# A transformer layer with mixture of experts on one core: where the loop of expert items starts, when the residual is added, and in which order the last item ends

## The chip, the cores and the metric

The kernel runs on one core of a Trainium2 chip. The metric is the device time of one execution in microseconds (us), as a median over runs.

## The reference, cut to what matters

One decoder layer over 256 tokens of width 1024 in float32: two mixers, a cross-attention, and at the end a mixture of 32 experts of which each token takes four. Only the experts matter here, with the residual sum around them:

```python
h = h + moe_ffn(rms_norm(h, norm_ffn_g), router_w, router_b, mlp1_w, mlp1_b, mlp2_w, mlp2_b)
...
    def expert_block(args):
        tok, wr, e = args
        hb = xpad[tok] @ mlp1_w[e] + mlp1_b[e]
        yb = clamped_swiglu(hb) @ mlp2_w[e] + mlp2_b[e]
        return yb * wr[:, None].astype(yb.dtype)
...
    y = jax.ops.segment_sum(ys.reshape(R, D), row_tok, num_segments=T + 1)[:T]
```

## The kernel before, in words

The first 350 us compute the mixers, the attention and the router. What follows is a sequence of "items". An item is one expert with up to 64 of its tokens (`SLOTS`), so each expert has one item, and an expert with more than 64 tokens would have more. In this run there are 32 items, numbered `i` from 0 to 31; `i = 2j + par`, and items `2j` and `2j+1` are a pair, since the tokens of two items are gathered together.

**Weights.** An item reads 24,576 floats per partition (12.6 MB): six pieces `c` = 0 to 5 of 2 MB. Pieces 0 to 3 are the first layer (`hidden`, L1010), piece 4 is the first half of the second layer (`second_open`, L1053), piece 5 the other half (L1148, in the last item `second_close`, L1070). They lie in one ring, `sb_ring`, that holds exactly one item. SyncE's queue (`SPq`, L2236) issues the load of piece `c` of the next item as soon as TensorE has used piece `c` of this one (semaphore `piece_used`). Some loads take two pieces at once (4 MB). For items 10 to 20 a quarter of piece 0 and 1 has been put aside in free buffers. In the last item piece 4 comes in two halves (the second is `late_in_0`), piece 5 in a half and two quarters (`late_in_1`, `late_in_2`).

**TensorE's work in an item**, in its order: the bias (L998), `hidden` for the two halves of the expert's width, between them the transposed gates (L1095), the transposes of the activation (`turn_act`, L1038), and the scatter (L986): the product of the selection matrix with the result `yb` of the item before, added in PSUM into the output. The output has 256 rows by 1024 columns in banks 0 to 3: banks 0 and 2 hold the left 512 columns, 1 and 3 the right 512 columns, for the token tiles `tt` 0 and 1. In an odd item the gather of the next pair (L976) follows. VectorE and ScalarE work between these steps: limits and product of the SwiGLU (VectorE L1687 to L1694), the sigmoid and the copies out of PSUM (ScalarE L1731).

**The order of items in the code.** Items 0 and 1 are written out; then TensorE waits for the table of items (`tabled`, made by VectorE in `second_tables`), loads the number of pairs from it into a register (L1158), and a loop over `j` runs two items per turn. After the loop two matmuls with the identity (L1163) add the residual `h` to the right columns (banks 1 and 3); for the left columns VectorE adds it at the end (L1718). Items 30 and 31 are written out again.

**The end of item 31.** The products of piece 5 are split by columns of `yb`: the left 256 (`second_close(i, 0, ...)`, bank 7) and the right 256 (`second_close(i, 1, ...)`, bank 4, by two quarters of K). Each half has its own copy by ScalarE into `yb` (semaphore `y_out`), its own scatter (`last_scatter`, L1086), and its own way out: VectorE adds the residual for the left 512 columns (`out_left`) and SyncE writes them out; ScalarE copies the right 512 (`right_half`, semaphore `out_right`) and issues the write itself (L2065).

Of the kernel before, what the change touches and what calls it, by code (L numbers as in the profile page):

```python
# [21 lines left out]
TT = T // P  # L22
# [9 lines left out]
NE, TOPK = 32, 4  # L32
# [3 lines left out]
ITEMS = NE + EXTRA  # L36
# [59 lines left out]
def build(nc, a, out):  # L96

    ctx = ExitStack()
    with ctx:
# [39 lines left out]
        tabi = sb("tabi", 64, dt=I32)  # L139
# [170 lines left out]
        def _(pe):  # L310
# [765 lines left out]
            def last_scatter(side):  # L1076

                pe.wait_ge(sem("y_out"), last_pair * 2 + 3 + side)
                cols = slice(256 * side, 256 * side + 256)
                if side:  # L1080
                    pe.wait_ge(sem("out_left"), 2)
                    pe.wait_ge(sem("out_right"), 2)
                for tt in range(TT):
                    for o2 in range(2):
                        r = slice(64 * o2, 64 * o2 + 64)
                        mm = pe.matmul(psum[:, 2 * tt + o2, cols], selgT[1][r, tt, :], yb[r, cols],  # L1086
                                       start=False, stop=False, skip_group_check=True)
                    mm.then_inc(sem("scattered"), 1)
# [9 lines left out]
            def item(j, par, first=False, last=False):  # L1098
# [20 lines left out]
                if last and par:  # L1119
# [6 lines left out]
                    last_scatter(0)  # L1126
                    pe.wait_ge(sem("late_in_2"), 16)
                    second_close(i, 1, (1,), bank=4).then_inc(sem("piece_used"), 1)
                    last_scatter(1)
# [26 lines left out]
            item(0, 1)  # L1156
            pe.wait_ge(sem("tabled"), 1)
            last_pair = pe.value_load(tabi[0:1, 0:1], min_val=NE // 2 - 1, max_val=(ITEMS + 1) // 2 - 1)  # L1158
            with pe.Fori(1, last_pair) as j:
                for par in range(2):  # L1160
                    item(j, par)
# [3 lines left out]
            for par in range(2):  # L1165
                item(last_pair, par, last=True)
# [17 lines left out]
        def _(dve):  # L1184
# [439 lines left out]
            def second_tables():  # L1624
# [9 lines left out]

                link(dve.tensor_scalar(it4[:, 0:8], iotas[:, 0:16:2], upto[:, NE - 1:NE], None, ALU.is_le))
# [34 lines left out]
            def item(j, par, first=False, last=False):  # L1670
# [10 lines left out]
                for n in range(2):  # L1681
# [14 lines left out]
                    if n == 0:  # L1696
                        dve.wait_ge(sem("gated_turned"), i + 2)
                        dve.tensor_copy(selgT[par], view(psum[:, 7, 0:256], 0, TT, P)).then_inc(sem("selgT"), 1)
                light(i + 1)
# [22 lines left out]
        def _(act):  # L1722
# [308 lines left out]
            def item(i, last=False):  # L2031
# [17 lines left out]
                if last:  # L2049
                    act.wait_ge(sem("half_used"), 4)  # L2050
                    f(yb[:, 0:256], psum[:, 7, 0:256], ACT.Copy).then_inc(sem("y_out"), 1)
                    for tt in range(TT):
                        right_half(0, tt)
# [19 lines left out]
            for tt in range(TT):  # L2073
                right_half(1, tt)
# [325 lines left out]
```

## Time and profile before

| | us |
|---|---|
| median of 3 runs | 1247.18 |
| lowest and highest | 1246.99, 1249.02 |
| the profiled execution | 1246.46 |
| its span in the trace | 1244.6 |
| TensorE busy | 1209.9 (97%) |
| VectorE, ScalarE, GpSimd busy | 375.1, 191.6, 76.7 |
| read from HBM | 440.75 MB |

The profile is one execution. Times in the rows below are counted from the start of its span; the execution's own time is 1.9 us longer than the span. A float32 matmul stands in the trace as two records, so `x16` is eight matmuls. An idle time in brackets names what ended it.

### The profile page before, as it was taken

The page shows a single profiled execution, that of the slowest core. Times are in us where ns is not written, and L with a number is a line of the kernel's source. Part 1 is how long each engine was busy: PE and PEld are TensorE (multiplying, and loading weights), DVE is VectorE, ACT ScalarE, POOL GpSimd, SP SyncE. Part 2 cuts the span into 40 slices and gives each one's busy share as a digit, 9 for nine tenths or more (in the row PEclk, how much of TensorE's full clock was granted, in tenths as well). Part 3 has the DMA queues.
Part 4 walks back from the last instruction along what each step waited for, and adds up shares of the span by engine and source line. Part 5 has one row for each costly group of instructions (what it writes and reads, how often), then busy time and mean ns, then how long its engine had stood idle before and what let it go on. Part 6 is the DMA issues. An engine that isn't in the chain of part 4 may idle for free.

```text
span 1244.6 us, 19074 instructions
## 1 busy us (share of the span) xinstructions
PE 1209.9 (97%) x7728; PEld 612.5 (49%) x7728; DVE 375.1 (30%) x857; ACT 191.6 (15%) x437; POOL 76.7 (6%) x118
## 2 busy tenths in 40 slices
PE   9999999999999999999899999999999898989998
PEld 8888778888844333333334343443433242433333
DVE  4457795314064121212122122222212121212111
ACT  2332357214110000000000000000000000000001
POOL 7210012010100000000000001000000000000000
PEclk9999999999999999999999999999999999999999
DMA  7333212494789999999999999999999999999997
GB/s 267 135 137 133 103 37 71 150 430 164 310 340 427 427 429 427 435 434 431 430 433 431 433 431 432 431 430 433 431 433 432 431 434 431 432 427 429 429 427 317
DMA packets 28558, 442.46 MB, mean 355 GB/s; under 512 B 3168, under 2 KB 4320, under 8 KB 6240
## 3 DMA queue, kind: packets, MB, share of 16 engines
q1 hardware_dynamic: 27360, 440.23, 84.0%
q10 hardware_dynamic: 1152, 1.57, 0.4%
q8 instruction: 34, 0.56, 0.2%
q14 instruction: 12, 0.10, 0.0%
HBM read 440.75 MB, written 1.05 MB: 355 GB/s over the span
## 4 chain that ended last, share of the span: by engine, by line
PE 74%; DMA 23%; DVE 1%; ACT 1%; issue 1%; ACTq 0%; SPq 0%; DVEq 0%
PE ps L1010 28%; DMA sb_ring<-in_mlp_w 23%; PE ps L332 8%; PE ps L1053 5%; PE ps L1148 5%; PE ps L976 3%; PE ps L986 3%; PE ps L692 2%; PE ps L832 2%; PE ps L783 2%; PE ps L998 2%; PE ps L567 1%; PE ps L1038 1%; PE ps L345 1%; PE ps L433 1%
## 5 line engine op out<-in xcount | busy, mean ns | idle before, releaser
L1010 PE MATMUL ps<-sb_ring,sb_xv 128*64 128x512 f32 x2048 | 456.0, 598 | 24.3 <-DMA sb_ring<-in_mlp_w 24.1
L1010 PEld LDWEIGHTS ps<-sb_ring,sb_xv 128*64 128x64 f32 x2048 | 142.2, 137 | 312.8 <-issue 277.9
L1687 DVE TENSOR_SCALAR sb_early<-ps 128x256 f32<-128x256 f32 x64 | 27.2, 425 | 624.4 <-PE ps L1010 619.0
L1053 PE MATMUL ps<-sb_ring,sb_xv 128*64 128x512 f32 (+1 forms) x528 | 117.1, 586 | 0.3
L1148 PE MATMUL ps<-sb_ring,sb_xv 128*64 128x512 f32 x496 | 111.8, 592 | 0.0
L1731 ACT ACTIVATE sb_early<-sb_early 128x256 f32<-128x256 f32 (+2 forms) x69 | 28.2, 409 | 504.7 <-DVE sb_early L1687 499.5
L1148 PEld LDWEIGHTS ps<-sb_ring,sb_xv 128*64 128x64 f32 x496 | 36.7, 137 | 69.7 <-issue 69.7
L1053 PEld LDWEIGHTS ps<-sb_ring,sb_xv 128*64 128x64 f32 x528 | 36.0, 137 | 58.8 <-issue 56.1
L1731 ACT ACTIVATE sb_early<-ps 128x512 f32<-128x512 f32 (+2 forms) x39 | 21.2, 543 | 273.6 <-PE ps L1148 260.0
L986 PE MATMUL ps<-sb_early 64*128 64x512 f32 x248 | 61.6, 615 | 0.0
L332 PE MATMUL ps<-sb_hnT,sb_wsl 128*128 128x256 f32 x256 | 56.1, 379 | 0.0
L976 PE MATMUL ps<-sb_early,sb_hnT 128*128 128x128 f32 x480 | 56.1, 275 | 0.0
L976 PEld LDWEIGHTS ps<-sb_early,sb_hnT 128*128 128x128 f32 x480 | 54.8, 192 | 0.0
L332 PEld LDWEIGHTS ps<-sb_hnT,sb_wsl 128*128 128x128 f32 x256 | 48.7, 190 | 7.0 <-issue 0.5
L1657 DVE TENSOR_TENSOR sb_xv<-ps,sb_xv 128x512 f32<-128x512 f32 x32 | 22.1, 692 | 54.3 <-PE ps L976 54.1
L1194 DVE SCALAR_TENSOR_TENSOR sb_early<-sb_early 128x256 f32<-128x256 f32 x64 | 37.5, 586 | 2.2
L1038 PEld LDWEIGHTS ps<-sb_ident,sb_xv 128*128 128x128 f32 x128 | 12.9, 141 | 50.5 <-issue 26.0
L998 PE MATMUL ps<-sb_early,sb_hot 32*64 32x512 f32 x256 | 35.9, 613 | 0.0
L692 PE MATMUL ps<-sb_wsl,sb_ox 128*128 128x256 f32 x128 | 31.6, 391 | 0.0
L986 PEld LDWEIGHTS ps<-sb_early 64*128 64x128 f32 x248 | 21.4, 186 | 20.4 <-issue 20.4
L1731 ACT ACTIVATE sb_xv<-ps 128x256 f32<-128x256 f32 x64 | 24.0, 375 | 47.9 <-PE ps L1038 47.9
L1038 PE MATMUL ps<-sb_ident,sb_xv 128*128 128x128 f32 x128 | 28.0, 301 | 0.5 <-DVE sb_xv L1694 0.3
(374 smaller groups left out, 1075.7 us busy)
## 6 DMA issues: line engine op xcount, KB each, us to landing
sb_ring<-in_mlp_w SPq DMA_DIRECT2D x55, 4096.0 KB, 19.1
sb_ring<-in_mlp_w SPq DMA_DIRECT2D x54, 2048.0 KB, 17.3
sb_ring<-in_mlp_w SPq DMA_DIRECT2D x11, 3072.0 KB, 15.7
sb_wsl<-in_w_front SPq DMA_DIRECT2D x31, 1024.0 KB, 4.8
sb_ring<-in_mlp_w SPq DMA_DIRECT2D x10, 1024.0 KB, 7.5
sb_wsl<-in_mlp_w SPq DMA_DIRECT2D x3, 1024.0 KB, 9.0
sb_spare<-in_mlp_w SPq DMA_DIRECT2D x2, 1024.0 KB, 9.3
sb_ring<-in_mlp_w SPq DMA_DIRECT2D x4, 512.0 KB, 13.8
```

The lines of the kernel that those rows point to most:

```text
L332: mm = pe.matmul(t[:, g * T:(g + 1) * T], w[:, k, g * P:(g + 1) * P], act[:, k, :], start=k == 0, stop=k == KD - 1)
L692: return pe.matmul(t[:, 0:T], memT[:, k, tt * P:(tt + 1) * P], wjob(J_XV[j])[:, k, :], start=k == 0, stop=k == KD - 1)
L976: mm = pe.matmul(psum[:, 4 + k // 4, k % 4 * PAIR:(k % 4 + 1) * PAIR], h[:, tt, k * P:(k + 1) * P], sel[:, tt, :], start=tt == 0, stop=tt ...
L986: mm = pe.matmul(psum[:, 2 * tt + o2, :], selgT[par][r, tt, :], yb[r, :], start=False, stop=False, skip_group_check=True)
L998: return pe.matmul(psum[64 * half:64 * half + 64, 4 + n, :], hot[r, :], bias1[r, :], start=not last, stop=last)
L1010: mm = pe.matmul(psum[64 * half:64 * half + 64, 4 + n, :], xgT[:, k, SLOTS * par:SLOTS * par + SLOTS], ring[:, at + 512 * half:at + 512 * ...
L1038: mm = pe.transpose(psum[:, 6, m * P:(m + 1) * P], actv[:, m * P:(m + 1) * P], ident[:, :])
L1053: mm = pe.matmul(psum[64 * o2:64 * o2 + 64, bank, cols], actT[:, m, 64 * q:64 * q + 64], ring[:, at + 512 * o2 + cols.start:at + 512 * o2 ...
L1148: mm = pe.matmul(view(psum[64 * o2:64 * o2 + 64, 7, :], 0, 2, 256), actT[:, 2 + at // 512 % 2, 64 * (at // 1024):64 * (at // 1024) + 64], ...
L1194: return dve.scalar_tensor_tensor(out=o, in0=x, scalar=s, in1=y, op0=op0, op1=op1)
L1687: dve.tensor_scalar(gl, psum[:, 4 + n, 0:256], 7.0, None, ALU.min).then_inc(sem("glu"), 1)
L1731: return act.activation(o, x, func, **kw)
```

## The change

Three edits.

1. On TensorE item 0 is written out, then the two residual matmuls (now L1157) follow, then the wait for the table and the register load (L1160), and then a loop over `j` from 0 whose turn is item `2j+1` and item `2j+2`. Item 31 alone is written out after it. VectorE's and ScalarE's loops stay as they were; but VectorE makes the table of items earlier, in item 0 between the two halves of the expert's width (`item_table`), since TensorE wants it before item 1.
2. In the last item TensorE does all products with weights first, and then both scatters. The right scatter waits for the left's way out tile by tile (`tt + 1`) and no longer for both tiles.
3. ScalarE copies the right half of `yb` before it takes out the left scatter's result.

```diff
@@ last_scatter @@
                 cols = slice(256 * side, 256 * side + 256)
-                if side:
-                    pe.wait_ge(sem("out_left"), 2)
-                    pe.wait_ge(sem("out_right"), 2)
                 for tt in range(TT):
+                    if side:
+                        pe.wait_ge(sem("out_left"), tt + 1)
+                        pe.wait_ge(sem("out_right"), tt + 1)
@@ TensorE, item, last @@
                     second_close(i, 1, (0,), bank=4)
-                    last_scatter(0)
                     pe.wait_ge(sem("late_in_2"), 16)
                     second_close(i, 1, (1,), bank=4).then_inc(sem("piece_used"), 1)
+                    last_scatter(0)
                     last_scatter(1)
@@ TensorE, order of items @@
             item(0, 0, first=True)
-            item(0, 1)
-            pe.wait_ge(sem("tabled"), 1)
-            last_pair = pe.value_load(tabi[0:1, 0:1], min_val=NE // 2 - 1, max_val=(ITEMS + 1) // 2 - 1)
-            with pe.Fori(1, last_pair) as j:
-                for par in range(2):
-                    item(j, par)
             for bank in (1, 3):
                 pe.matmul(psum[:, bank, :], ident[:, :], h[:, bank // 2, bank % 2 * 512:bank % 2 * 512 + 512],
                           start=False, stop=False, skip_group_check=True)
-            for par in range(2):
-                item(last_pair, par, last=True)
+            pe.wait_ge(sem("tabled"), 1)
+            last_pair = pe.value_load(tabi[0:1, 0:1], min_val=NE // 2 - 1, max_val=(ITEMS + 1) // 2 - 1)
+            with pe.Fori(0, last_pair) as j:
+                item(j, 1)
+                item(j + 1, 0)
+            item(last_pair, 1, last=True)
@@ VectorE, item @@
                         dve.tensor_copy(selgT[par], view(psum[:, 7, 0:256], 0, TT, P)).then_inc(sem("selgT"), 1)
+                        if first:
+                            item_table()
@@ ScalarE, item @@
                     f(yb[:, 0:256], psum[:, 7, 0:256], ACT.Copy).then_inc(sem("y_out"), 1)
-                    for tt in range(TT):
-                        right_half(0, tt)
                 act.wait_ge(sem("piece_used"), i * PIECES + PIECES)
@@ ScalarE, after the last item @@
-            for tt in range(TT):
-                right_half(1, tt)
+            for side in range(2):
+                for tt in range(TT):
+                    right_half(side, tt)
```

The order of TensorE's instructions at the end of item 0 and the start of item 1, first before (where item 1 follows item 0 at once, and the load of the register comes only behind item 1):

```order
L1148 MATMUL ps<-sb_ring,sb_xv 64x512 x7
L1158 TENSOR_LOAD sb_tabi [waits tabled]
L1158 ISA x2
L1159 UNCONDITIONAL_BRANCH
L1159 ISA
L1101 ISA [waits slots_in]
```

and after the change, at the join of item 0 and item 1:

```order
+L1157 MATMUL ps<-sb_hnT,sb_ident 128x512 x2
+L1160 TENSOR_LOAD sb_tabi [waits tabled]
+L1160 ISA x2
+L1161 UNCONDITIONAL_BRANCH
+L1161 ISA
```

The residual matmuls and the register load have moved to the join of items 0 and 1. In the difference below the join of items 29 and 30, where the residual stood, loses it, and the loop's branch moves to between items `2j+2` and `2j+3`:

```order
 L1053 MATMUL ps<-sb_ring,sb_xv 64x512 x8
 L1148 MATMUL ps<-sb_ring,sb_xv 64x512 x8
-L1159 REGISTER_ALU
-L1159 COMPARE_AND_BRANCH
-L1163 MATMUL ps<-sb_hnT,sb_ident 128x512 x2
 L1100 ISA
 L1101 ISA
```

These rows are now the middle of the loop's body, with nothing between the two items.

TensorE's last instructions in item 31, as a difference; L1070 are products with weights and L1086 are scatters:

```order
 L1070 MATMUL ps<-sb_ring,sb_xv 64x256 [waits late_in_1]
 L1070 MATMUL ps<-sb_ring,sb_xv 64x256 x3
+L1070 MATMUL ps<-sb_ring,sb_xv 64x256 [waits late_in_2]
+L1070 MATMUL ps<-sb_ring,sb_xv 64x256 x3
 L1086 MATMUL ps<-sb_early 128x256 [waits y_out]
 L1086 MATMUL ps<-sb_early 128x256 x3
-L1070 MATMUL ps<-sb_ring,sb_xv 64x256 [waits late_in_2]
-L1070 MATMUL ps<-sb_ring,sb_xv 64x256 x3
 L1086 MATMUL ps<-sb_early 128x256 [waits out_right,out_left,y_out]
-L1086 MATMUL ps<-sb_early 128x256 x3
+L1086 MATMUL ps<-sb_early 128x256
+L1086 MATMUL ps<-sb_early 128x256 [waits out_right,out_left]
+L1086 MATMUL ps<-sb_early 128x256
```

The last four products have moved ahead of the left scatter, and the right scatter has become two parts, each with a wait of its own.

## Rows read from the trace of the kernel before

**Rows 1.** The page, part 2 (40 slices of 31 us): share and rate of the DMA.

```profile
DMA  7333212494789999999999999999999999999997
GB/s 267 135 137 133 103 37 71 150 430 164 310 340 427 427 429 427 435 434 431 430 433 431 433 431 432 431 430 433 431 433 432 431 434 431 432 427 429 429 427 317
```

**Rows 2.** Waits of TensorE: us in total, times, longest.

```profile
PE ps L1010 <- DMA sb_ring<-in_mlp_w: 24.1, 18, 2.3
```

**Rows 3.** SyncE's issues around 400 us and their landing (last column, us); last: an output write.

```profile
392.01 0.33 SPq L2236 DMA_DIRECT2D sb_ring<-in_mlp_w  x1
sb_ring<-in_mlp_w SPq DMA_DIRECT2D x1, 2048.0 KB, 13.4
...
401.83 0.33 SPq L2236 DMA_DIRECT2D sb_ring<-in_mlp_w  x1
sb_ring<-in_mlp_w SPq DMA_DIRECT2D x1, 2048.0 KB, 9.2
...
out_h<-sb_hnT ACTq DMA_DIRECT2D x4, 128.0 KB, 2.0
```

**Rows 4.** Timeline of TensorE: start, us, at the joins 1 to 2 and 3 to 4.

```profile
401.48 3.60 PE L1148 MATMUL ps<-sb_ring,sb_xv 128*64 128x512 f32 x16
405.01 1.09 PE L998 MATMUL ps<-sb_early,sb_hot 32*64 32x512 f32 x8
...
455.24 3.60 PE L1148 MATMUL ps<-sb_ring,sb_xv 128*64 128x512 f32 x16
458.77 1.09 PE L998 MATMUL ps<-sb_early,sb_hot 32*64 32x512 f32 x8
```

**Rows 5.** Timeline, the join of items 29 and 30 with the residual.

```profile
1184.34 1.98 PE L1163 MATMUL ps<-sb_hnT,sb_ident 128*128 128x512 f32 x4
...
1186.25 1.09 PE L998 MATMUL ps<-sb_early,sb_hot 32*64 32x512 f32 x8
```

**Rows 6.** Timeline of TensorE in item 31, the two waits for weights.

```profile
1222.05 3.65 PE L1010 MATMUL ps<-sb_ring,sb_xv 128*64 128x512 f32 x16 [0.16 <-DMA sb_ring<-in_mlp_w]
...
1226.94 3.65 PE L1010 MATMUL ps<-sb_ring,sb_xv 128*64 128x512 f32 x16 [0.86 <-DMA sb_ring<-in_mlp_w]
```

**Rows 7.** DMA queues: the whole span; 408 to 411 us; 1210 to 1213 us.

```profile
q8 instruction: 34, 0.56, 0.2%
...
q8 instruction: 1, 0.02, 2.2%
...
q8 instruction: 1, 0.02, 2.3%
```

**Rows 8.** The chain that ended last, from the last load that it waits for.

```profile
1201.92 24.98 DMA sb_ring<-in_mlp_w
...
1234.78 2.59 PE ps L1070 x24
1237.37 0.66 PE ps L1086 x4
...
1238.05 0.39 ACT sb_hnT L1731
...
1238.94 0.39 ACT sb_hnT L1731
...
1241.88 0.38 ACT sb_hnT L1731
```

**Rows 9.** The issue of the last quarter of weights (`late_in_2`), and its landing.

```profile
1212.62 0.33 SPq L2236 DMA_DIRECT2D sb_ring<-in_mlp_w  x1
sb_ring<-in_mlp_w SPq DMA_DIRECT2D x1, 512.0 KB, 24.2
```

**Rows 10.** Timeline of VectorE: its idle time in item 0, and the table's first and last step.

```profile
367.23 0.42 DVE L1687 TENSOR_SCALAR sb_early<-ps 128x256 f32<-128x256 f32 x1 [5.35 <-PE ps L998]
...
377.89 0.23 DVE L1635 TENSOR_SCALAR sb_early<-sb_iotas,sb_early 128x8 f32<-128x8 f32 x1
...
379.80 0.20 DVE L1645 CAST sb_tabi<-sb_early 128x64 int32<-128x64 f32 x1
```

More of the change, by code:

```diff
@@ L1633, in second_tables, with item_table @@
                     link(dve.reduce_sum(gate[:, tt, NE:ITEMS], made, AX))
+            def item_table():
                 link(dve.tensor_scalar(it4[:, 0:8], iotas[:, 0:16:2], upto[:, NE - 1:NE], None, ALU.is_le))
```

## The prediction

> **What bounds the kernel now.** I read the page's slices first, then TensorE's waits, then the SyncE queue's issues with their landings, then the timeline at the places that the change touches, and last the chain that ended last. The slices [rows 1] show that from slice 13 (about 370 us) on the DMA's share is nine tenths in every slice but the last, at 427 to 435 GB/s: the weights stream without a break from item 1 to the end. TensorE looks just as busy, but it does wait for the weights: 24.1 us in 18 waits, 2.3 us at most [rows 2]. So two runners of nearly equal speed are coupled through the ring. TensorE can't pass the stream, and the stream can't pass TensorE by more than the loads that are issued and not yet landed. How many these are can be read from an issue and its landing. At 401.83 SyncE issues a 2 MB load that lands 9.2 us later; at 1201.92 one lands 25.0 us after its issue [rows 3, 8]. The reserve of issued loads is thin at the beginning and deep at the end.
>
> What follows is the rule for every edit in the loop: time taken from TensorE gives nothing where the next thing it waits for is a landing whose moment the stream sets, and time added to TensorE costs nothing as long as the stream never runs dry. In item 31 the waits are there: TensorE starts at 1222.05 and at 1226.94 on weights that have just landed [rows 6], and the chain that ended last goes back from there to a load that was issued at 1201.92 and landed at 1226.90 [rows 8]. From 1226.94 to the end of the span it is a plain chain of 17.7 us, of which the last 7 us are the part that the change reorders.
>
> **The residual leaves the end.** It stands at the join of items 29 and 30: L1163 starts at 1184.34 and the bias of item 30 at 1186.25 [rows 5], so it takes 1.91 us of TensorE's time. Without it item 30 runs 1.91 us earlier. The next waits for weights are the two in item 31. The loads that end them were issued long before (25.0 us ahead of landing for the last of them [rows 8]), in a stream that is full, so an earlier issue doesn't land earlier. The 1.91 us become a longer wait. Gain at the end: 0 (the bounds are 0 and 1.91).
>
> **The residual at the beginning.** The same two matmuls now delay item 1 and all after it by 1.91 us, until a wait for weights takes the delay up. This delays the issues too. Is the reserve deep enough? The thinnest point that I find is the issue at 401.83. The load before it was issued at 392.01 and landed 13.4 us later, at 405.4 [rows 3]. 2 MB take 2.097 MB / 430 GB/s = 4.9 us in the stream [rows 1], so behind that load the next one can land at 410.3. An output write of 128 KB that has the queues to itself takes 2.0 us from issue to landing [rows 3]; a 2 MB load alone would then take 2.0 us and 4.6 us for its further bytes, 6.6 us. Issued at 401.83 it could land at 408.4. The reserve is 410.3 - 408.4 = 1.9 us, and the delay is 1.91. So the stream runs just to the edge of dry. A reserve of zero would cost the whole 1.9 us, and the reserve that I compute costs 0; since the 16 DMA queues don't all end a load together, some will stand idle for a moment, but the landing is that of the last one, which has the most reserve. I take +0.2 us, with 0 and +1.9 as bounds.
>
> **The register load and the table.** The wait for `tabled` and the load L1160 move with the residual to the join of items 0 and 1. Before, the load stood at the join of items 1 and 2, and there the bias starts 3.53 us after the first of the 16 records of L1148 (401.48 to 405.01); at the join of items 3 and 4, which has the loop's branch, it is 3.53 us as well (455.24 to 458.77) [rows 4]. Neither costs anything that can be seen, because the sequencer runs ahead of the matmuls; 1.91 us of residual matmuls ahead of it are more cover, not less. The table itself takes VectorE from 377.89 to 380.00, 2.1 us, and moves into an idle time of 5.35 us in item 0 that ends at 367.23 [rows 10]: done by about 364, before item 0's second product on VectorE and long before TensorE comes to item 1. Cost 0. If that cover were missing, item 0's second product on VectorE would be up to 2.1 us late, and `turn_act` behind it.
>
> **The loop.** TensorE's turn begins with the odd item. The loop runs 15 turns in place of 14, and its branch stands at another join. By rows 4 a branch costs 0. Its code is shorter by two items, about 140 matmuls of four instructions (a weight load and a matmul, twice each), 560 in all. In the window of 408 to 411 us stands one of them [rows 7], and the load issued at 401.83 lands at 411.0, 0.7 us after the 410.3 of the even stream. There is one again at 1210 to 1213, in the middle of the last item's weights. If one of the two that go away is of this kind, the stream is 0.7 us shorter. I give that half a chance and take -0.3 us (bounds 0 and -1.4).
>
> The Trainium skill ("Runtime: NRT & Kernel Launch", section "Instruction fetch mechanics") says that instructions come in blocks of 16 KB or 256 instructions, and that a taken branch whose target is outside the buffered blocks stalls the engine until it is fetched, so that unrolled code is to be preferred. On the block's size this trace agrees (0.56 MB in 34 transfers); the stall doesn't show at this loop's branch. By that rule each turn would pay, and the loop with one more turn would be slower.
>
> **The end.** Times as in the trace before; a shift of the stream moves them all. Weight products L1070 start at 1234.78 by the chain and their 24 records take 2.59 us; then the left scatter at 1237.37, whose first result ScalarE takes at 1238.05, and the second half of the products; ScalarE copies the right half of `yb` only behind its two left copies (1238.05 and 1238.94) and their writes; its last copy starts at 1241.88 [rows 8]. After the change: 32 records at 0.108 us each from 1234.78 end at 1238.2, the left scatter starts there, 0.85 us later than before, and its first result is taken at 1238.05 + 0.85 = 1238.9. The right copy of `yb` runs before that, at about 1238.3, so it is no longer on ScalarE's path. From then on ScalarE is the bound: four copies, each with the issue of a write behind it. Its cycle is 1238.94 - 1238.05 = 0.89 us. The fourth copy starts at 1238.9 + 3 x 0.89 = 1241.55, against 1241.88: a gain of 0.33 us, say 0.35. The scatter of the right side is in time: its second tile waits for the second left copy (1238.9 + 0.89 + 0.39 = 1240.2), and its result is ready 0.68 us later (1237.37 to 1238.05), at 1240.9. The last weights land at 1212.62 + 24.2 = 1236.8 [rows 9]; the products that need them now start at 1234.78 + 2.59 = 1237.4, still 0.6 us behind. So -0.35 us; bounds -0.9 (ScalarE's copy and write taken out of the chain whole) and +0.3 (the last quarter's weights are late, or a scatter behind the copies).
>
> **Sum.** 0 + 0.2 + 0 - 0.3 - 0.35 = -0.45 us. The profiled execution took 1246.46 us (span 1244.6), 0.7 us below the median of 1247.18. Off the median: 1246.7 us. A measurement of this kernel tells about 0.2%, 2.5 us, from no change.
>
> **Rivals.**
> 1. *The stream runs dry at the beginning.* The reserve of 1.9 us is computed from one output write; if it is smaller, up to the whole delay of 1.91 us passes into the stream, and the waits of 24.1 us [rows 2] show that the stream sets the end. Time: +0.5 to +1.9 instead of +0.2, about 1247.2 to 1248.7. For it: the reserve is as thin as the delay. Against: all loads from 410 on have more.
> 2. *Slower: the join of items 0 and 1 stalls.* The register load waits until the residual matmuls are through, or the fetch of the loop's first block is late. Every us of stall X adds to 1.91, and all above the reserve of 1.9 goes into the stream: X - 0.65 against the median. It decides from X = 3.2 us on (+2.5). A wait of 5 us would give 1251.5. For it: the load now stands ahead of all items but one, where the reserve is thinnest. Against: the 3.53 us of rows 4.
> 3. *Faster: the weights don't set the end.* If TensorE's 1.91 us were a gain after all and a fetch of 0.7 us and 0.35 us came on top, it would be 1244.2. Against it stands the wait of 0.86 us at 1226.94.
> 4. *The end loses.* The left scatter now starts 0.85 us later and hides nothing; if the right scatter waits longer than I compute, +0.3 instead of -0.35: 1247.4.
>
> **Chances.** The forecast (1246.3 to 1247.1) 0.5; rival 1 0.22; rival 2 0.06; rival 3 0.06; rival 4 0.16. The range leaves out rivals 2 and 3 and the edge of rival 1, and takes in the stray of a median of three (1246.99 to 1249.02): 1245.3 to 1248.7. Faster by over 0.2%: rival 3, and little else, 0.06. Slower: rival 2, 0.07. Within 0.2%: 0.87.
>
> **What would show it.** The two waits in item 31 come back, longer by up to 1.9 us, and TensorE's waits on weights total more than 24.1 us less what the beginning takes up. At the join of items 0 and 1 the bias of item 1 starts 1.9 us later than before, with nothing but the residual between. The load that follows the one at 401.83's place lands at the old moment plus 0.2. q8 shows 32 transfers. At the end the last scatter comes as two parts, and ScalarE's last copy starts 14.6 us after the start at 1226.94 instead of 14.9. I am wrong if a stall stands at the join, if the slices near 400 us lose rate, or if item 31 shows no wait for weights.

## The result, and the profile after

The changed kernel takes 1249.37 us (median of 22 runs, 1247.21 to 1250.74). The kernel before, run beside it, takes 1247.32 us (22 runs, 1245.72 to 1249.83). The ratio is 1.0015, with a 95% interval of 1.0009 to 1.002: slower by 2.0 us (the interval is 1.1 to 2.5). The forecast was 1246.7 and its range ended at 1248.7, so the prediction was wrong, in the sign too. The profiled execution of the changed kernel took 1249.38 us with a span of 1247.6 us, 3.0 us more than the span before.

The page of the changed kernel, the DMA's share and rate in 40 slices of 31 us and the instruction queue, to be read against [rows 1, 7]:

```profile
DMA  7433212493889999999999999999999999999997
GB/s 267 136 136 131 103 37 71 158 432 154 320 340 407 421 429 429 438 428 434 430 429 434 431 420 430 431 433 427 435 425 432 435 432 429 435 426 429 429 428 316
...
q8 instruction: 32, 0.52, 0.2%
```

The two slices from 374 to 437 us fall from 427 and 427 GB/s [rows 1] to 407 and 421: here something is missing. Behind them the stream of weights is as full as before but for one slice near 730 us (420 against 431). Two of the 34 instruction transfers are gone.

TensorE's timeline of the changed kernel (start, us, line and tiles) at the join of items 0 and 1, where the residual stands now:

```profile
372.85 3.60 PE L1148 MATMUL ps<-sb_ring,sb_xv 128*64 128x512 f32 x16
376.38 1.98 PE L1157 MATMUL ps<-sb_hnT,sb_ident 128*128 128x512 f32 x4
378.29 1.09 PE L998 MATMUL ps<-sb_early,sb_hot 32*64 32x512 f32 x8
```

L1148 to the residual is 3.53 us, the time of every other join [rows 4], and from the residual to the bias of item 1 it is 1.91 us, the residual's own time [rows 5]. The register load, the table and the loop's branch stand here too and take nothing. So nothing stalls at the join, and item 1 starts 1.91 us later.

SyncE's queue in the changed kernel: the two issues that follow, and the time from issue to landing (last column of the second row of each pair). Behind them a load near the end.

```profile
383.55 0.35 SPq L2237 DMA_DIRECT2D sb_ring<-in_mlp_w  x1
sb_ring<-in_mlp_w SPq DMA_DIRECT2D x1, 2048.0 KB, 7.8
...
403.77 0.33 SPq L2237 DMA_DIRECT2D sb_ring<-in_mlp_w  x1
sb_ring<-in_mlp_w SPq DMA_DIRECT2D x1, 2048.0 KB, 10.3
...
1204.85 0.33 SPq L2237 DMA_DIRECT2D sb_ring<-in_mlp_w  x1
sb_ring<-in_mlp_w SPq DMA_DIRECT2D x1, 2048.0 KB, 25.5
```

The second load answers to the one issued at 401.83 and landed at 411.0 [rows 3]. It is issued 1.94 us later and lands at 403.77 + 10.3 = 414.1, which is 3.1 us later. The third lands at 1230.4, where its counterpart landed at 1226.9 [rows 8]: 3.5 us later. By the landings of this pair of executions nearly all of the loss is there by 414 us, and nothing gives it back. How 3.1 us can come of a delay of 1.94 is taken up in the last section. How full the stream is around these issues is seen in two windows of 4 us (the last two columns are the DMA's share and rate). The kernel before:

```profile
383.00:387.00 4.00, 4.00 (x22) 1.31 (x20) 1.94 (x5) 0.42 (x1) 0.00 (x0) 1.00 1.00 416
403.00:407.00 4.00, 4.00 (x24) 1.04 (x22) 0.00 (x0) 0.60 (x1) 0.00 (x0) 1.00 1.03 430
```

and the changed kernel:

```profile
383.00:387.00 4.00, 4.00 (x20) 1.26 (x18) 0.56 (x2) 0.10 (x1) 0.00 (x0) 1.00 0.81 285
403.00:407.00 4.00, 4.00 (x24) 1.19 (x20) 0.00 (x0) 0.00 (x0) 0.00 (x0) 1.00 0.91 340
```

Queues run empty twice, at 383 to 387 us (a share of 0.81 in place of 1.00) and at 403 to 407 (0.91 in place of 1.03).

TensorE's waits of the changed kernel: the sum over the span, and the timeline of items 30 and 31, where the brackets hold the wait and what ended it:

```profile
PE ps L1010 <- DMA sb_ring<-in_mlp_w: 26.9, 20, 2.3
```

```profile
1201.02 1.51 PE L1010 MATMUL ps<-sb_ring,sb_xv 128*64 128x512 f32 x6 [1.19 <-DMA sb_ring<-in_mlp_w]
...
1225.51 3.65 PE L1010 MATMUL ps<-sb_ring,sb_xv 128*64 128x512 f32 x16 [0.28 <-DMA sb_ring<-in_mlp_w]
...
1230.42 1.08 PE L1010 MATMUL ps<-sb_ring,sb_xv 128*64 128x512 f32 x4 [0.89 <-DMA sb_ring<-in_mlp_w]
```

The time that TensorE saved at the join of items 29 and 30 is a wait again, already in item 30 (1.19 us, new). The two waits of item 31 stand where they stood [rows 6], 0.28 and 0.89 us long against 0.16 and 0.86, and 3.5 us later. The total is 26.9 us in 20 waits against 24.1 in 18 [rows 2].

The chain that ended last, in the changed kernel, from the last load to the last copy:

```profile
1204.85 25.52 DMA sb_ring<-in_mlp_w
...
1238.25 3.45 PE ps L1070 x32
1241.71 0.66 PE ps L1086 x4
...
1242.39 0.39 ACT sb_hnT L1733
...
1243.28 0.39 ACT sb_hnT L1733
...
1244.15 0.39 ACT sb_hnT L1733
...
1245.01 0.38 ACT sb_hnT L1733
```

The last copy starts 1245.01 - 1230.42 = 14.6 us after the wait's end; before it was 1241.88 - 1226.94 = 14.9 [rows 6, 8]. The distance from that wait's end to the end of the span is 17.2 us, before 17.7.

### The profile page after: what moved, and what is told of

It reads as the page before. It is cut to its first block, busy times and chain, and to the rows that moved or that the text cites. A ratio compares the mean times of both kernels' runs of the same rounds, so it can differ in the third digit from the quotient of the medians.

```text
span 1247.6 us, 19130 instructions
## 1 busy us (share of the span) xinstructions
PE 1210.3 (97%) x7728; PEld 613.0 (49%) x7728; DVE 375.2 (30%) x857; ACT 191.6 (15%) x437; POOL 76.7 (6%) x118
## 4 chain that ended last, share of the span: by engine, by line
PE 70%; DMA 25%; DVE 3%; ACT 1%; issue 1%; ACTq 0%; SPq 0%; POOL 0%; DVEq 0%; POOLq 0%
PE ps L1010 28%; DMA sb_ring<-in_mlp_w 25%; PE ps L332 8%; PE ps L1053 5%; PE ps L1148 5%; PE ps L976 3%; PE ps L986 2%; PE ps L832 2%; PE ps L783 2%; PE ps L692 2%; PE ps L998 2%; PE ps L1038 1%; PE ps L345 1%; PE ps L433 1%; PE ps L416 1%
## 5 line engine op out<-in xcount | busy, mean ns | idle before, releaser
L1010 PE MATMUL ps<-sb_ring,sb_xv 128*64 128x512 f32 x2048 | 456.2, 598 | 27.2 <-DMA sb_ring<-in_mlp_w 26.9
L1148 PE MATMUL ps<-sb_ring,sb_xv 128*64 128x512 f32 x496 | 111.9, 593 | 0.0
L1148 PEld LDWEIGHTS ps<-sb_ring,sb_xv 128*64 128x64 f32 x496 | 36.8, 137 | 69.8 <-issue 69.8
```

The costliest lines, as they stand in the source:

```text
L1010: mm = pe.matmul(psum[64 * half:64 * half + 64, 4 + n, :], xgT[:, k, SLOTS * par:SLOTS * par + SLOTS], ring[:, at + 512 * half:at + 512 * ...
L1148: mm = pe.matmul(view(psum[64 * o2:64 * o2 + 64, 7, :], 0, 2, 256), actT[:, 2 + at // 512 % 2, 64 * (at // 1024):64 * (at // 1024) + 64], ...
```

## Experiments

Two theories stand at the start. **Dry stream:** the residual behind item 0 empties the queues near 383 and 403 us, and the weights are late by that up to the end. **Rival, code:** the new loop with its earlier register load, its other branch and its other blocks of instructions is what costs. e1, e2 and e3 each take one edit alone, and e4 is a variant of e2; these four ran side by side on one chip. The table has all eleven (medians; the ratio is to runs of the kernel before on the same chip, whose medians were 1247.24, 1247.57 and 1247.65 in the three batches).

| kernel | us | ratio | 95% interval |
|---|---|---|---|
| e1_tail | 1246.91 | 0.9998 | 0.999 to 1.0007 |
| e2_residual_item0 | 1249.64 | 1.0019 | 1.001 to 1.0027 |
| e3_loop | 1247.22 | 1.0002 | 0.9993 to 1.001 |
| e4_residual_item1 | 1248.71 | 1.0009 | 1.0 to 1.0018 |
| e6_residual_twice | 1251.19 | 1.0031 | 1.0018 to 1.0043 |
| e7_residual_item4 | 1247.80 | 1.0003 | 0.9994 to 1.0013 |
| e8_residual_item10 | 1249.59 | 1.0016 | 1.0007 to 1.0025 |
| e9_residual_item24 | 1248.16 | 1.0009 | 1.0 to 1.0018 |
| e10_residual_halves | 1249.01 | 1.0012 | 1.0003 to 1.0021 |
| e11_halves_tail | 1246.94 | 0.9994 | 0.9985 to 1.0003 |
| e5_loop_tail | 1246.64 | 0.9993 | 0.9984 to 1.0002 |

**e1_tail: the new end alone** (edits 2 and 3 of the change, on the kernel before).

```diff
                 for tt in range(TT):
+                    if side:
+                        pe.wait_ge(sem("out_left"), tt + 1)
...
                     second_close(i, 1, (0,), bank=4)
-                    last_scatter(0)
...
                     second_close(i, 1, (1,), bank=4).then_inc(sem("piece_used"), 1)
+                    last_scatter(0)
```

> Only edits 2 and 3 (the order at the end of item 31), on the kernel before. From the wait at 1226.94 to the end of the span the kernel before takes 17.7 us and the changed one 17.2 us. Theory of the thin reserve (the loss is in the stream of weights near 400 us, the end is a gain): 17.2 us here as well, the median 0.3 to 0.6 us below the kernel before, and the landings near 400 us as before. Rival (the end only looks shorter because the stream ended late): 17.7 us and no gain.

Measured: -0.33 us in the medians, with an interval that holds zero. The chain that ended last in e1_tail:

```profile
1234.94 3.45 PE ps L1070 x32
1238.39 0.66 PE ps L1086 x4
1239.07 0.39 ACT sb_hnT L1731
...
1241.69 0.38 ACT sb_hnT L1731
```

The scatter starts when the 32 products are through, and the four copies of ScalarE follow at 2.62 / 3 = 0.87 us. The last wait for weights ends at 1227.10 here, so the last copy starts 14.6 us behind it, against 14.9 before. The gain of a third of a microsecond is read from the trace; the timing alone (-1.2 to +0.9 us) couldn't tell it from nothing. The end isn't what makes the kernel slower.

**e2_residual_item0: the residual alone goes behind item 0**; loop, table and end stay.

```diff
             item(0, 0, first=True)
+            for bank in (1, 3):
+                pe.matmul(psum[:, bank, :], ident[:, :], h[:, bank // 2, bank % 2 * 512:bank % 2 * 512 + 512],
+                          start=False, stop=False, skip_group_check=True)
             item(0, 1)
...
-            for bank in (1, 3):
-                pe.matmul(psum[:, bank, :], ident[:, :], h[:, bank // 2, bank % 2 * 512:bank % 2 * 512 + 512],
-                          start=False, stop=False, skip_group_check=True)
             for par in range(2):
                 item(last_pair, par, last=True)
```

> Only the residual matmuls moved behind item 0, on the kernel before; items 0 and 1 are written out, the loop starts at item 2 and the table stays where it was. Thin reserve: the DMA's rate dips near 384 and 405 us, the waits in item 31 come 2 to 3.5 us later than at 1222.05 and 1226.94, the median is 1.5 to 3 us above the kernel before. Rival (the loop's new shape, its register load and its instruction blocks, cost the time): no dip, within 0.5 us of the kernel before.

Measured: 1249.64, +2.4 us (1.2 to 3.4). The whole loss is in this edit. Its windows:

```profile
383.00:387.00 4.00, 4.00 (x20) 1.21 (x16) 0.12 (x1) 0.00 (x0) 0.00 (x0) 1.00 0.84 313
403.00:407.00 4.00, 4.00 (x22) 1.30 (x18) 0.25 (x2) 0.00 (x0) 0.00 (x0) 1.00 0.87 344
```

Queues stand empty in both windows, as in the changed kernel.

**e3_loop: loop, early table and register load alone.** The residual goes just ahead of item 31, the end stays old.

```diff
             item(0, 0, first=True)
-            item(0, 1)
...
-            with pe.Fori(1, last_pair) as j:
-                for par in range(2):
-                    item(j, par)
+            with pe.Fori(0, last_pair) as j:
+                item(j, 1)
+                item(j + 1, 0)
...
-            for par in range(2):
-                item(last_pair, par, last=True)
+            item(last_pair, 1, last=True)
...
```

> Only the new loop (item 2j+1 and 2j+2 in a turn, the table made in item 0, the register load before item 1) on the kernel before; the residual stands behind the loop, ahead of item 31, and the end is the old one. Thin reserve: no dip near 384 and 405 us, within 0.7 us of the kernel before. Rival (the loop's shape costs it): 1.5 to 3 us above the kernel before.

Measured: 1247.22 against 1247.24, nothing (interval -0.9 to +1.2). The code rival falls. The three single edits add up to -0.33 + 2.4 + 0 = +2.1 us, and the change measures +2.05. Each of the three is uncertain by about 1 us, so a sum as close as that is in part luck, but nothing speaks for a loss that only the edits together would have.

**e4_residual_item1: the residual one item later**, behind item 1 (the diff is that of e2, one line further down). If only the loads near 383 and 403 us are thin, it should be nearly free here.

> Only the residual matmuls moved, but behind item 1 instead of item 0; otherwise the kernel before. Thin reserve: the issues delayed are those from 409.98 on, which have a deeper reserve than the one at 401.83, so no dip, within 0.5 us of the kernel before. Rival (1.91 us more work of TensorE anywhere early cost the same, because TensorE and not the stream is the bound until the first wait at 523 us): the same loss as with the residual behind item 0.

Measured: 1248.71, +1.5 us by the medians, +1.1 by the ratio (0.0 to +2.2). My expectation missed. In its trace the stream stays full at 403 to 407 (0.98) and at 413 to 417 (1.02). The issue that the residual now delays is this one:

```profile
412.00 0.33 SPq L2236 DMA_DIRECT2D sb_ring<-in_mlp_w  x1
sb_ring<-in_mlp_w SPq DMA_DIRECT2D x1, 2048.0 KB, 9.0
```

In the kernel before its counterpart is issued at 409.98 and takes 10.6 us:

```profile
sb_ring<-in_mlp_w SPq DMA_DIRECT2D x1, 2048.0 KB, 10.6
```

So it is issued 2.0 us later and lands at 421.0 against 420.6, 0.4 us later: here most of the delay is absorbed, and the prediction's "all loads from 410 on have more" holds for this load. The landings of this execution slip further on: the load issued at 440.42 lands 0.5 us after its counterpart, the next one (444.37 + 17.3 = 461.7, against 442.34 + 17.5 = 459.8) 1.9 us after it, with an instruction transfer of 16 KB between 458 and 460 us. That is a mark of one late queue and not of an empty stream. What e4's loss comes from isn't shown.

**e6_residual_twice: e2 with the residual's two matmuls issued twice**, so that TensorE is 3.8 us late. The right columns then hold the residual twice.

> The residual matmuls behind item 0 as before, but twice (four matmuls, 3.8 us of TensorE), so the right columns get the residual twice; otherwise the kernel before. Thin reserve: all of the second 1.91 us lies beyond the reserve, so it passes whole into the stream: 1.9 us or more above the kernel with the residual once behind item 0, that is 4 to 5.5 us above the kernel before. Rival (the loss comes from where the instruction fetches fall on the weights' queues, whatever the delay): no more than the 2.4 us of the single residual.

Measured: 1251.19, 3.9 us over the kernel before by the ratio (2.2 to 5.4) and 1.5 us more than e2. The second 1.91 us cost about 1.5 us and the first 2.4, each uncertain by about 1 us. I had expected 4 to 5.5; 3.9 is just under it. The rival, no more than the 2.4 us of the single residual, falls: the fastest of e6's runs (1250.73) lies above e2's median of 1249.64. The queues are emptier still in its first window:

```profile
383.00:387.00 4.00, 4.00 (x22) 1.31 (x20) 0.00 (x0) 0.00 (x0) 0.00 (x0) 1.00 0.56 195
403.00:407.00 4.00, 4.00 (x22) 1.35 (x20) 1.50 (x6) 0.00 (x0) 0.00 (x0) 1.00 0.92 393
```

Here a 2 MB load is issued at 385.77 into queues that are nearly idle, and it lands 7.0 us later:

```profile
385.77 0.35 SPq L2239 DMA_DIRECT2D sb_ring<-in_mlp_w  x1
sb_ring<-in_mlp_w SPq DMA_DIRECT2D x1, 2048.0 KB, 7.0
```

That is a measured price of a 2 MB load by itself: 7.0 us, of which 4.9 are its transfer and 2.1 the rest of the way. The prediction had 6.6 from the write of 128 KB.

**e7, e8, e9: where is the residual free?** The old loop is split in two, and the residual stands between the two loops: ahead of item 4, of item 10 and of item 24. The diff is that of e7; e8 has `5` and e9 has `12` in the place of `2`.

```diff
-            with pe.Fori(1, last_pair) as j:
+            with pe.Fori(1, 2) as j:
                 for par in range(2):
                     item(j, par)
             for bank in (1, 3):
                 pe.matmul(psum[:, bank, :], ident[:, :], h[:, bank // 2, bank % 2 * 512:bank % 2 * 512 + 512],
                           start=False, stop=False, skip_group_check=True)
+            with pe.Fori(2, last_pair) as j:
+                for par in range(2):
+                    item(j, par)
```

> The residual ahead of item 4 (458 us), by splitting the loop in two with the same body. The reserve of issued loads there is deeper (loads land 15 us and more after their issue), and the delay is taken up by the wait for weights near 523 us. Thin reserve: within 0.5 us of the kernel before. Rival (work that TensorE gets anywhere ahead of its first wait for weights costs its length): 1.5 to 2.5 us above it.

> The residual ahead of item 10 (631 us), same split at another pair. From here to about 930 us TensorE waits for no weights and the reserve runs down to its least at 900 us. Thin reserve, with a second thin place: a delay of 1.91 us at the head of this stretch isn't taken up, the load issued near 900 us finds nearly nothing ahead of it, and the stream loses 0.3 to 1.5 us. Without a second thin place: as with the residual ahead of item 4.

> The residual ahead of item 24 (1012 us), same split again; a stretch where TensorE waits for weights in nearly every item and the reserve is deep. All theories: within 0.5 us of the kernel before. It is the control for the split of the loop: should it be slower, the split itself costs, and the two others are to be read against it.

Measured: +0.3 us for item 4 (interval -0.7 to +1.6), +2.0 for item 10 (+0.9 to +3.1), +0.6 to +1.1 for item 24 (0.0 to +2.2). Ahead of item 4 the residual is free within the measurement, and the first wait for weights behind it is 1.29 us long (at 524.28) where the kernel before waits 2.25 us (at 523.29). Item 24 was meant as the control for the split of the loop, and it missed its 0.5 us: its interval just touches 1, and I can't tell its small loss from none. So item 10 has to be read against its neighbours, which have the split too and ran beside it: its median is 1.8 us above e7's, which is clear of the spread of the runs, and 1.4 us above e9's, which isn't quite. Item 10 is the head of a stretch from 631 to 930 us in which TensorE never waits for weights, so nothing there takes up a delay. The thin issue of [rows 3] has a near twin in it. The kernel before at 900 us, and below it e8_residual_item10 at the same load:

```profile
900.05 0.33 SPq L2236 DMA_DIRECT2D sb_ring<-in_mlp_w  x1
...
sb_ring<-in_mlp_w SPq DMA_DIRECT2D x1, 4096.0 KB, 14.5
```

```profile
901.85 0.33 SPq L2239 DMA_DIRECT2D sb_ring<-in_mlp_w  x1
sb_ring<-in_mlp_w SPq DMA_DIRECT2D x1, 4096.0 KB, 14.0
```

The load has 4 MB. In idle queues it would take the 7.0 us of e6 and 4.9 us for the second 2 MB, 11.9 us by estimate. So its last queue has 14.5 - 11.9 = 2.6 us of earlier work ahead of it. For the load at 401.83 it is 9.2 - 7.0 = 2.2 us, and for the load issued at 1201.92, 25.0 - 7.0 = 18 us [rows 3, 8]. Five hundred microseconds in, the stream is nearly as thin as at the beginning. In e8 the issue is 1.80 us later and the landing 1.3 us: of the delay, 1.3 us have passed into the stream by 916 us, in a profiled execution that took 1246.95 us and was itself the fastest of e8's. That item 10 costs more than item 4 is shown by the timing; that it costs by queues that run empty in this stretch is read from the landings alone, since no window of 2 us there shows a clear hole.

**e10 and e11: a deeper reserve at the beginning.** In item 2's loads the pieces 0 and 4 are issued as two halves, the first as soon as the first half of item 1's piece has been used, 1.7 us earlier. e10 has this on e2 (residual behind item 0), e11 has it on e1 (residual in its old place, new end).

```diff
...
-            with sp.Fori(2, COARSE) as i:
+            for c in range(PIECES):
+                half = PIECE * c + PIECE // 2
+                if c in (0, 4):
+                    sp.wait_ge(sem("early_used"), (0, 4).index(c) + 1)
+                    piece(2, c, at=(PIECE * c, half))
+                sp.wait_ge(sem("piece_used"), PIECES + c + 1)
+                piece(2, c, at=(half if c in (0, 4) else PIECE * c, PIECE * (c + 1)))
+            with sp.Fori(3, COARSE) as i:
```

TensorE's side of the edit, which raises `early_used` and waits for one more load of pieces 0 and 4, isn't shown.

> The kernel with the residual behind item 0 alone (2.4 us above the kernel before), and with a deeper reserve: during item 1 the loads of pieces 0 and 4 of item 2 are issued in two halves, the first when TensorE has used half of the piece, 1.7 us before. The delay of 1.91 us stays. Thin reserve: the two issues near 384 and 404 us find the stream still full, and the landings up to 420 us come 0 to 1 us later than in the kernel before, not 2 us; the median is 0.3 to 1.3 us above the kernel before (the second thin place, 640 to 900 us, is not mended). Rival (the delay itself costs, wherever the stream stands): 2.4 us above it.

> The kernel before with the new end (edits 2 and 3) and the early halves, the residual in its old place. In the kernel before the stream was just not dry at these issues, so the halves alone bring 0 to 0.5 us; with the end 0.3 to 0.9 us below the kernel before.

Measured: e10 1249.01, +1.4 us, against +2.4 without the halves; e11 1246.94, the same as e1 within the measurement. e10's windows:

```profile
383.00:387.00 4.00, 4.00 (x20) 1.21 (x16) 0.11 (x1) 0.00 (x0) 0.00 (x0) 1.00 0.96 391
403.00:407.00 4.00, 4.00 (x22) 1.30 (x18) 0.26 (x2) 0.00 (x0) 0.00 (x0) 1.00 1.01 414
```

and its issue of the second half near 404 us:

```profile
404.09 0.33 SPq L2243 DMA_DIRECT2D sb_ring<-in_mlp_w  x1
sb_ring<-in_mlp_w SPq DMA_DIRECT2D x1, 1024.0 KB, 7.4
```

The same residual at the same place empties the queues much less (0.96 and 1.01 in place of 0.84 and 0.87), and the piece is complete at 404.09 + 7.4 = 411.5, 0.5 us after the 411.0 of before, where the changed kernel has 414.1. (In e10's execution the loads behind item 0 are already issued 0.5 us later than in the kernel before's.) So the holes near 383 and 403 us are a matter of how early the loads are issued. The time of the kernel didn't follow all the way: by the medians 1.0 us came back and 1.4 us stay. The intervals of e2 and e10 overlap, so the size of what came back is uncertain, and e2 ran on another chip. e11 ran beside e10 and has the same halves without the delay: e10 is 2.1 us above it, of which about 0.35 are e11's new end. So the delay still costs some 1.7 us where loads are issued in halves.

**e5_loop_tail: the change with the residual taken away from the beginning** (it stands just ahead of item 31).

```diff
             item(0, 0, first=True)
-            for bank in (1, 3):
-                pe.matmul(psum[:, bank, :], ident[:, :], h[:, bank // 2, bank % 2 * 512:bank % 2 * 512 + 512],
-                          start=False, stop=False, skip_group_check=True)
...
+            for bank in (1, 3):
+                pe.matmul(psum[:, bank, :], ident[:, :], h[:, bank // 2, bank % 2 * 512:bank % 2 * 512 + 512],
+                          start=False, stop=False, skip_group_check=True)
             item(last_pair, 1, last=True)
```

> The changed kernel with one thing undone: the residual matmuls stand behind the loop, ahead of item 31, instead of behind item 0. Thin reserve: all of the changed kernel's loss is in the residual's place, so 2.0 to 2.8 us below the changed kernel, and 0.3 us below the kernel before. Rival (loop and residual lose together, by the fetches): above the kernel before.

Measured: 1246.64, ratio 0.9993 (0.9984 to 1.0002). It keeps the loop, the early table and the new end, and is 2.7 us below the changed kernel's 1249.37 (measured on another chip). By the ratios, each to the kernel before on its own chip, the difference is 2.7 us too. e5 is the best version of the study, though its gain on the kernel before (1.0 us by the medians) isn't larger than the interval. Its windows at 383 and 403 us are full again (1.00 and 0.98).

**The two holes in one number.** The rate of the DMA over 375 to 417 us, both holes and the stretch around them, from the one trace of each kernel. What is missing against the kernel before is (427 - rate) x 42 us, divided by 430 GB/s. The last column is the time against the kernel before by the medians.

| kernel | TensorE late behind item 0 by | GB/s | missing, us | time, us |
|---|---|---|---|---|
| before | 0 | 427 | 0 | |
| e1, e5, e7, e8, e11 | 0 | 426 to 427 | 0 to 0.1 | -1.0 to +2.0 |
| e3, e4, e9 | 0 | 424 to 425 | 0.2 to 0.3 | 0 to +1.5 |
| changed kernel | 1.91 | 407 | 2.0 | +2.05 |
| e2 | 1.91 | 409 | 1.8 | +2.4 |
| e6 | 3.8 | 394 | 3.2 | +3.6 |
| e10, loads in halves | 1.91 | 417 | 1.0 | +1.4 |

Every kernel that delays item 1 is short of bytes here and no other is; twice the delay nearly doubles the hole, and earlier issues halve it. This order is the strongest sign for the dry stream. The column isn't a price to a tenth: a load counts as landed when the last of its queues is through. e8's loss (+2.0) arises elsewhere, and so does whatever e4 loses.

## Why the prediction was wrong

**The step that failed is "The residual at the beginning": "I take +0.2 us, with 0 and +1.9 as bounds."** Moving the residual alone measures +2.4 us (e2), above the upper bound. The step went wrong in three places.

- *The reserve was a difference of two nearly equal numbers, 1.9 us against a delay of 1.91.* One of the two loads it came from, the one alone in the queues, was derived from a write of 128 KB (6.6 us); e6 shows 7.0 us. With that the load could land at 408.8, the reserve is 410.3 - 408.8 = 1.5 us instead of 1.9, and 0.4 us of the delay would pass. A result that sits on the edge should have been priced at the middle of its bounds at least.
- *"the landing is that of the last one, which has the most reserve"* took one queue for all, and this is the step that mattered most. In the changed kernel the load issued at 383.55 still has 7.8 - 7.0 = 0.8 us ahead of it on the last queue, and yet the DMA's share is down to 0.81. The other queues stand idle, and bytes that they don't move then are moved later. The trace has the completion of a load on each of its 16 queues. In the kernel before, the load of 401.83 is through on them 7.0 to 9.2 us after its issue, 7.6 on the mean; the lone load of e6 takes 6.7 to 7.0, 6.8 on the mean. So the last queue had 2.2 us of reserve and the mean queue 0.8 us, against a delay of 1.91. The step also looked at the issue at 401.83 only. The one at 381.60 is as thin (8.05 us on the mean, so 1.2 us of reserve), and queues run empty twice:

```profile
381.60 0.35 SPq L2236 DMA_DIRECT2D sb_ring<-in_mlp_w  x1
sb_ring<-in_mlp_w SPq DMA_DIRECT2D x1, 2048.0 KB, 9.1
```

- *"all loads from 410 on have more"* holds for the load at 409.98 (2.4 us of reserve on the mean queue, and e4's trace shows no hole), but not for the whole loop. Between 631 and 930 us the stream is nearly as thin once the size of a load is taken off (2.6 us on the last queue and 1.5 on the mean at 900.05), and a delay ahead of item 10 costs 2.0 us (e8). The prediction compared 9.2 with 25.0 us at the two ends and nothing in between.

That the hole grows with the delay (e2, e6) and shrinks with a deeper queue of loads at the same residual (e10) shows the mechanism. What isn't settled is how the 1.4 us that e10 still loses divide: 1.0 us of transfer is missing by 417 us, though the last queue is hardly late (0.5 us at 411), and the stretch from 631 to 930 us is the next place where a delay can pass into the stream; that it does so in e10's slower executions was only argued.

**The residual leaves the end: 0.** Right in the sum. The saved 1.91 us became waits: 1.19 us in item 30, where the prediction expected none before item 31, and the waits of item 31 stood as before.

**The register load and the table, and the loop's branch: 0.** Right, by the join (3.53 and 1.91 us) and by e3 (1247.22 against 1247.24). So rival 2 falls. The prediction also read a stall at each turn out of the Trainium skill ("Runtime: NRT & Kernel Launch", section "Instruction fetch mechanics"). That rule speaks only of a branch whose target is outside the buffered blocks, and here there is no such branch in the loop: between 520 and 1205 us of the kernel before, some twelve turns, the trace has no transfer on q8 at all, and in the changed kernel none from 408 to 1215 us. The loop's code isn't fetched again. So e3, with one turn more, is no test of the page's rule, and the even 3.53 us of [rows 4] don't show that queued matmuls would hide a fetch.

**Fewer instruction fetches: -0.3.** The count was right (32 transfers against 34), the gain isn't seen: e3 has the two fewer as well and measures 0. e7, e8 and e9 have 36, and e7 with two more loses 0.3 us by the median. A fetch does stand in the window where a landing is late, but which fetch goes away matters. Before, two stand between 430 and 520 us; the changed kernel has none there. The one near the last weights, of which the prediction gave half a chance to go, is still there (1210 to 1213 us before; behind 1215 us now).

**The end: -0.35.** Right by the traces: 14.6 us from the wait to the last copy, as predicted, in the changed kernel and in e1. That e1's medians give -0.33 us as well is luck in part, since their interval is 2 us wide.

**The rivals.** Rival 1, the dry stream, had the mechanism, the place and a chance of 0.22; its time was up to 1248.7. It was under-priced twice: in the chance, since reserve and delay were equal, and in size, since it stopped at the delay's own length. Rival 3, that the weights don't set the end, falls with the 0.89 us wait at 1230.42. Rival 4 falls with the 14.6 us of e1.

## What to carry to other kernels

Where a stream of loads sets the end, work taken off the compute engine gains nothing and work added to it costs up to its whole length or a little more, wherever few loads are issued ahead. Take the time from issue to landing, subtract what the same load takes in idle queues, and look for the smallest rest over the whole loop, in every stretch without a wait and not at its ends only (here 2.2 us at 402, 2.6 us at 900, 18 us at 1202). This is the reserve of the last queue; the mean queue has less (0.8 us at 402), and it is the mean queue that makes the hole. Filler work belongs just ahead of a long wait for weights (item 4: free within the measurement) or to the end (items 30 and 31), and an estimate that puts a delay just inside a reserve of the same size is a coin toss.

## What the runs showed of the hardware that I had not expected

**A landing can be late by one queue alone, and stays so.** In the changed kernel the load of 403.77 is issued 1.94 us later than before and lands 3.1 us later. By the completions on its 16 queues, 13 are through by 411.3 us and 14 by 411.9, the last at 414.0; the next load is through on 14 queues by 416.8 and on the last at 419.0. So 1.9 us are the delay, and the rest is one queue that lags, behind which every later load lands late. It isn't the price of an empty queue: e2 has the same delay at the same place, issues this load at 404.21 and has it landed 9.1 us later, at 413.3, which is 2.4 us later at the issue and 2.3 at the landing. An instruction transfer of 16 KB stands on one of the 16 queues between 406 and 408 us in the changed kernel, and one stands between 458 and 460 us where e4's landings slip by 1.4 us; that these transfers make the slow queue is likely but not shown, since the trace doesn't say which queue each took.

**TensorE's clock halves in a kernel in which it is 97% busy.** After one of the waits of 2.26 us the 32 records of the next products take 8.73 us in place of 7.09. e3_loop, timeline and window:

```profile
611.60 8.73 PE L1010 MATMUL ps<-sb_ring,sb_xv 128*64 128x512 f32 x32 [2.27 <-DMA sb_ring<-in_mlp_w]
...
605.00:615.00 10.00, 7.73 (x30) 2.27 (x28) 2.92 (x5) 0.42 (x1) 1.89 (x1) 0.83 0.98 423
```

and e10_residual_halves at the same place:

```profile
611.66 7.09 PE L1013 MATMUL ps<-sb_ring,sb_xv 128*64 128x512 f32 x32 [2.26 <-DMA sb_ring<-in_mlp_w]
...
605.00:615.00 10.00, 7.74 (x38) 2.56 (x36) 2.92 (x5) 0.42 (x1) 1.89 (x1) 1.00 1.01 436
```

The granted clock is 0.83 of full speed over the 10 us of the first (a stretch at 1.2 of 2.4 GHz) and 1.00 in the second, after the same wait. Which wait it follows changes from execution to execution: 523 us in the kernel before, 611 in seven of the experiments' profiles, 993 or 1051 in others; an execution has one to four such stretches. The Trainium skill ("TensorE: Matmul & The Clock Gate", Part 1) gives two levels for this gate, says that the moment of the switch at a kernel's start varies from run to run, and has a kernel whose waits for DMA bring the clock down again and again. The trace agrees on the two levels and that the drop comes behind a wait for DMA; here single waits do it, and the same wait in another execution doesn't. The drop costs 8.73 - 7.09 = 1.6 us of TensorE's time. 611 us is the last wait before the stretch without waits, and there the delay is carried into it: between 600 and 922 us the landings of those seven executions slip by 0.6 to 1.8 us against the kernel before, and in four others without it (changed kernel, e1, e9, e10) by -0.1 to +0.2. e8 has no drop at 611 us but the residual at 631, and its landings slip by 1.5 us. That this is why runs of one kernel fall into two groups some 1.5 us apart (e10: four at 1247.3 to 1247.8, seven at 1249.0 to 1250.6) was argued and not shown, and e5, whose execution had the slow stretch at 611 us, took 1246.37 us all the same. e4's profiled execution has the slow stretch at 611 us as well, so a part of its 1.5 us may be this.
